# Another order of the first stages: normalised rows and first projections among the modulation quarters

**Trace summary.** How to read it: one execution, slowest core, us unless ns; L and a number is a source line. 1 busy time by engine, 2 the same in 40 slices (tenths; PEclk the granted TensorE clock), 3 DMA queues, 4 the chain that set the end, 5 groups by cost and what they waited for, 6 DMA issues and landing times.

```text
span 1597.2 us, 29461 instructions; the slowest of 8 cores (1591.6 to 1597.2 us)
## 1 busy us (share of the span) xinstructions
PE 1493.1 (93%) x9624; PEld 825.2 (52%) x9624; DVE 957.6 (60%) x1848; ACT 855.1 (54%) x1773; POOL 171.2 (11%) x287
## 2 busy tenths in 40 slices
PE   1699999999999999998979999999999999999995
PEld 0266666454554545544436666644564454554552
DVE  1354345974746675764776444388564666666686
ACT  2723336765665637356474333576575574545754
POOL 4011111100000000001111111030000000000000
PEclk9999999999999999999999999999999999999998
DMA  9779995915055672736845798593424646174243
GB/s 205 134 121 145 156 171 91 165 30 106 14 132 120 113 152 29 158 78 137 149 79 101 129 176 152 109 145 67 67 54 80 172 79 157 31 157 107 80 93 132
DMA packets 131524, 182.69 MB, mean 114 GB/s; under 512 B 11952, under 2 KB 59056, under 8 KB 131120
## 3 DMA queue, kind: packets, MB, share of 16 engines
q0 software_dynamic: 59968, 94.91, 40.8%
q1 hardware_dynamic: 71408, 85.89, 18.1%
HBM read 206.18 MB, written 47.19 MB: 159 GB/s over the span
## 4 chain that ended last, share of the span: by engine, by line
PE 81%; DVE 7%; DMA 4%; ACT 4%; issue 3%; DVEq 0%; SPq 0%; ACTq 0%
PE ps L468 15%; PE ps L580 13%; PE ps L559 8%; PE ps L571 7%; PE ps L656 6%; PE ps L484 5%; PE ps L548 5%; PE ps L631 3%; DMA XT<-xT 3%; PE ps L469 2%; PE ps L617 2%; PE ps L616 2%; PE ps L581 2%; PE ps L657 2%; DMA st<-FST 2%
## 5 line engine op out<-in xcount | busy, mean ns | idle before, releaser
L580 PE MATMUL ps<-WB,HT 128*128 128x512 bf16 x1120 | 269.1, 380 | 13.4 <-DVE AR L1290 7.2
L468 PE MATMUL ps<-HT,WA 128*128 128x512 bf16 (+1 forms) x1176 | 241.8, 347 | 8.4 <-ACT HT L762 8.4
L1170 DVE SCALAR_TENSOR_TENSOR XT<-ps,MOD,XT 128x512 f32<-128x512 f32 (+1 forms) x240 | 151.3, 658 | 85.4 <-PE ps L561 41.7
L580 PEld LDWEIGHTS ps<-WB,HT 128*128 128x128 bf16 x1120 | 108.5, 98 | 145.8 <-issue 19.6
L1122 DVE TENSOR_TENSOR WB<-ps,FST 128x512 bf16<-128x512 f32 (+1 forms) x96 | 57.6, 603 | 189.5 <-ACT FST L778 187.2
L468 PEld LDWEIGHTS ps<-HT,WA 128*128 128x128 bf16 x1176 | 113.8, 98 | 107.3 <-issue 13.9
L778 ACT ACTIVATE FST<-ps 128x512 f32<-128x512 f32 (+1 forms) x96 | 50.3, 525 | 210.4 <-PE ps L469 201.4
L559 PE MATMUL ps<-AR 128*128 128x512 bf16 (+1 forms) x720 | 137.9, 343 | 2.6 <-ACT TB L877 2.6
L571 PE MATMUL ps<-HT,WA 128*128 128x512 bf16 (+1 forms) x672 | 135.5, 343 | 1.7 <-DVE AR L1290 1.7
L1326 DVE SCALAR_TENSOR_TENSOR FST<-FST,COLS,ps 128x512 f32<-128x512 f32 x128 | 87.9, 744 | 24.4 <-DMA st<-FST 12.6
L559 PEld LDWEIGHTS ps<-AR 128*128 128x128 bf16 x720 | 69.9, 98 | 62.9 <-issue 5.2
(11 more groups left out here) (239 smaller groups left out, 2744.0 us busy)
## 6 DMA issues: line engine op xcount, KB each, us to landing
st<-FST SPq DMA_DIRECT2D x160, 256.0 KB, 2.9
WA<-cwin POOLq DMA_DIRECT2D x68, 256.0 KB, 6.1
WB<-rwvg POOLq DMA_DIRECT2D x16, 1024.0 KB, 13.2
AR<-WB SPq DMA_DIRECT2D x128, 90.0 KB, 6.9
ADA<-adaw POOLq DMA_DIRECT2D x32, 256.0 KB, 7.8
FST<-adaw POOLq DMA_DIRECT2D x32, 256.0 KB, 7.2
AR<-cwout POOLq DMA_DIRECT2D x16, 512.0 KB, 32.2
WA<-rwqk POOLq DMA_DIRECT2D x32, 256.0 KB, 5.8
```

Of the source, the lines that this page charges most:

```text
L468: e.matmul(pa[:, :n], lhsT=w[:, kt, :], rhs=HT[:, kt, t0:t0 + n], start=(kt == 0), stop=False)
L580: e.matmul(pv[:], lhsT=HT[:, kt, t * 128:(t + 1) * 128], rhs=wv[:, kt, :], start=(kt == 0), stop=False)
L1170: e.scalar_tensor_tensor(out=XT[:, ft, t0:t0 + n], in0=pbank(key)[:, :n], scalar=MODS[l][:, 16 + ft, cond_of(bi):cond_of(bi) + 1], in1=XT[ ...
```

**Old kernel.**

| | us |
|---|---|
| time, median of 3 runs | 1596.68 (1595.5 to 1597.68) |
| profiled execution, its own time | 1598.69 |
| its span, core 0 (slowest of 1591.6 to 1597.2) | 1597.2 |
| TensorE busy | 1493.1 (93%) |
| VectorE busy | 957.6 (60%) |
| ScalarE busy | 855.1 (54%) |

**Task.**

```python
def adaln(cond, w, b):
    m = jax.nn.silu(cond) @ w + b
    return jnp.split(m, 3, axis=-1)
...
def conv_mixer(h, w_in, dw, dw_b, ln_g, ln_b, w_out):
    a, b, g = jnp.split(h @ w_in, 3, axis=-1)
    u = a * jax.nn.sigmoid(b)
    u = lax.conv_general_dilated(
        u, dw[:, None, :].astype(u.dtype), window_strides=(1,),
        padding=[(CONV_K // 2, CONV_K // 2)],
        dimension_numbers=('NWC', 'WIO', 'NWC'),
        feature_group_count=D_INNER) + dw_b
    u = jax.nn.silu(layer_norm(u, ln_g, ln_b))
    return (u * jax.nn.silu(g)) @ w_out
...
    for i in range(DEPTH):
        j = i // N_MIXERS
        sh_p, sc_p, gt_p = adaln(c_ctx[None, None, :], ada_w[i], ada_b[i])
        sh_s, sc_s, gt_s = adaln(c[:, None, :], ada_w[i], ada_b[i])
        hp = rms_norm(xp, norm_g[i]) * (1.0 + sc_p) + sh_p
        hs = rms_norm(xs, norm_g[i]) * (1.0 + sc_s) + sh_s
        if i % N_MIXERS == 0:
            op = conv_mixer(hp, ...)
            os_ = conv_mixer(hs, ...)
        else:
            op, s_ctx = retention_mixer(hp, ..., None, None)
            os_, _ = retention_mixer(hs, ..., state_ret[:, j], rope)
        xp = xp + gt_p * op
        xs = xs + gt_s * os_
```

**Patch.** x is loaded in four pieces per block, each with a semaphore, and the third block is asked for once the last modulation quarter is in. The parameters come in two parts, the second behind x. The weights of projection tiles 0 and 1 are asked for between the second and third modulation quarter, the taps in two parts once x is in. TensorE multiplies each pair of slices of block 1 with the weights of tiles 0 and 1 as soon as they are made, and six slices of block 2 with those of tile 0, ahead of the last modulation quarter. VectorE takes half of the squares of blocks 2 and 3. The rest of the projections of tiles 0 to 3 come in another order (`FIRST`), and the first PSUM banks are given by a list.

```diff
-        x_in = [Count(nc, f"x_in{k}", 16) for k in range(3)]
+        x_in = [[Count(nc, f"x_in{b}{k}", 16) for k in range(4)] for b in BI]
...
-        AB = PAIR0 + [(ct, bi) for ct in range(2, 16) for bi in BI]
+        FIRST = [(0, 0), (1, 0), (0, 1), (1, 1), (2, 0), (2, 1), (0, 2), (1, 2), (3, 0), (3, 1), (2, 2), (3, 2)]
+        START_RING = {("a", 0, 0): (0,), ("b", 0, 0): (1,), ("a", 1, 0): (2,), ("b", 1, 0): (3,), ("a", 0, 1): (5,), ("b", 0, 1): (4,), ("a", 1, 1): (6,), ("b", 1, 1): (7,)}
+
+        def ab_order(l):
+            return FIRST + [(ct, bi) for ct in range(4, 16) for bi in BI] if l == 0 else PAIR0 + [(ct, bi) for ct in range(2, 16) for bi in BI]
+
+        def ab_ring(l, name, ct, bi):
+            return START_RING.get((name, ct, bi), CONV) if l == 0 else CONV
+
+        def last_of_tf(l, kt, bi):
+
+            order = SCALES0 if l == 0 else [(k, b) for b in BI for k in range(8)]
+            earlier = [(b, k) for k, b in order[:order.index((kt, bi))] if k % 4 == kt % 4]
+            return earlier[-1] if earlier else None
+
+        SCALES0 = [(k, 0) for k in range(6)] + [(k, 1) for k in range(6)] + [(6, 0), (7, 0), (6, 1), (7, 1)] + [(k, 2) for k in range(8)]
...
-                pm = claim(("mod", l, ot), ring=ALL if l == 2 and ot < 16 else CONV if l or ot >= 16 else TAIL)
+                pm = claim(("mod", l, ot), ring=ALL if l == 2 and ot < 16 else CONV if l or ot >= 16 else (6, 7))
...
+            def first_products(cts, kt, bi):
+
+                t0, n = BLKS[bi]
+                q.wait_ge(act_done, ("ht", 0, bi, kt))
+                for ct in cts:
+                    for w_, name in ((0, "a"), (1, "b")):
+                        pa = claim((name, 0, ct, bi), ring=ab_ring(0, name, ct, bi)) if kt == 0 else ps[banks.where[(name, 0, ct, bi)]]
+                        q.wait_ge(ab_in(0, ct), ("ab", 0, ct))
+                        product = e.matmul(pa[:, :n], lhsT=ab_weights(0, ct, w_)[:, kt, :], rhs=HT[:, kt, t0:t0 + n], start=(kt == 0), stop=(kt == 7))
+                        if kt == 7:
+                            product.then_inc(*pe_done.mark((name, 0, ct, bi)))
...
-            for kt in range(8):
-                if kt == 4:
-                    rms_sums(0, 1)
-                mod_group(0, 8 + kt)
-                mod_group(0, kt)
+            for k in range(4):
+                if k == 2:
+                    for kt in range(4):
+                        rms_sum(0, kt, 1)
+                for kt in (2 * k, 2 * k + 1):
+                    mod_group(0, 8 + kt)
+                    mod_group(0, kt)
+                for kt in (2 * k, 2 * k + 1):
+                    first_products((0, 1), kt, 0)
+                if k == 2:
+                    for kt in range(4, 8):
+                        rms_sum(0, kt, 1)
+                if k >= 2:
+                    for kt in range(0 if k == 2 else 6, 6 if k == 2 else 8):
+                        first_products((0,), kt, 1)
+            conv_ab(0, 1, 1)
+            for ct, bi in FIRST[4:]:
+                conv_ab(0, ct, bi)
+                if (ct, bi) == (2, 0):
+                    rms_sums(0, 2)
...
-            rms_block(0, 0)
-            rms_block(0, 1)
             for kt in range(8):
+                rms_square(0, kt, 0)
+            rms_rs(0, 0)
+            for kt in range(8):
+                if kt == 4:
+                    rms_square(0, 0, 1)
+                    rms_square(0, 2, 1)
+                if kt == 6:
+                    rms_square(0, 4, 1)
+                    rms_square(0, 6, 1)
+                    rms_rs(0, 1)
+                    for k in range(6):
+                        rms_ht(0, k, 1)
                 rms_ht(0, kt, 0)
+            for kt in (6, 7):
+                rms_ht(0, kt, 1)
+            conv_sigmoid(0, 0, 0)
+            conv_sigmoid(0, 1, 0)
+            conv_sigmoid(0, 0, 1)
+            conv_sigmoid(0, 1, 1)
+            for kt in range(0, 8, 2):
+                rms_square(0, kt, 2)
+            rms_rs(0, 2)
+            for kt in range(8):
+                rms_ht(0, kt, 2)
+            for ct, bi in FIRST[4:]:
+                conv_sigmoid(0, ct, bi)
...
+            def first_square(bi, kt):
+
+                t0, n = BLKS[bi]
+                q.wait_ge(x_in[bi][kt // 2], "x")
+                q.wait_ge(pe_done, ("sqmm", 0, bi, kt - 4) if kt >= 4 else ("sqmm", 0, bi - 1, kt + 4))
+                e.tensor_tensor(out=TB[kt % 4][:, :n], in0=XT[:, kt, t0:t0 + n], in1=XT[:, kt, t0:t0 + n], op=ALU.mult).then_inc(*dve_done.mark(("sq", 0, bi, kt)))
...
-            q.wait_ge(prm_in, "prm")
-            e.tensor_copy(out=IDB[:], in_=prm("ident")).then_inc(*dve_done.mark("idb"))
-            e.tensor_copy(out=BAND[:], in_=prm("band")).then_inc(*dve_done.mark("band"))
+            q.wait_ge(prm_in[0], "prm")
             for kt in range(8):
+                if kt == 4:
+                    first_square(1, 1)
+                    first_square(1, 3)
+                if kt == 6:
+                    first_square(1, 5)
+                    first_square(1, 7)
+                    for k in range(6):
+                        rms_scale(0, k, 1)
                 mod_add(0, 8 + kt)
                 first_scale(kt)
                 mod_add(0, kt)
                 rms_scale(0, kt, 0)
+            q.wait_ge(prm_in[1], "prm")
+            e.tensor_copy(out=IDB[:], in_=prm("ident")).then_inc(*dve_done.mark("idb"))
+            e.tensor_copy(out=BAND[:], in_=prm("band")).then_inc(*dve_done.mark("band"))
+            for kt in (6, 7):
+                rms_scale(0, kt, 1)
+            q.wait_ge(pool_done, ("up0", 0))
+            conv_u(0, 0, 0)
+            conv_u(0, 1, 0)
+            conv_u(0, 0, 1)
+            conv_u(0, 1, 1)
+            for kt in range(1, 8, 2):
+                first_square(2, kt)
+            for kt in range(8):
+                rms_scale(0, kt, 2)
+            for ct, bi in FIRST[4:]:
+                conv_u(0, ct, bi)
+                if bi == 2:
+                    conv_pads(0, ct)
+                if (ct, bi) in ((3, 1), (3, 2)):
+                    for g in range(4):
+                        conv_band(0, bi - 1, g)
...
+                if l == 0:
+                    q.wait_ge(x_in[2][3], "x")
+                for k, (a, b) in enumerate(((0, 4), (4, 16))):
+                    e.dma_start(out=TAPS[:, a * 320:b * 320], in_=cdw_d[j, :, a * 320:b * 320], max_dma_last_dim=4096).then_inc(*taps_in[k].mark(l))
...
+                if k == 2:
+                    conv_wab(0, 0, 0)
+                    conv_wab(0, 0, 1)
...
-            e.dma_start(out=PRM[:], in_=prm_d[:]).then_inc(*prm_in.mark("prm"))
             e.dma_start(out=CONDT[:], in_=cond_d[:]).then_inc(*cond_in.mark("cond"))
+            cut = POFF["dpos"][0]
+            e.dma_start(out=PRM[:, 0:cut], in_=prm_d[:, 0:cut]).then_inc(*prm_in[0].mark("prm"))
             for bi, (t0, n) in enumerate(BLKS):
                 if bi == 2:
-                    q.wait_ge(ada0_in[1], "w")
-                e.dma_start(out=XT[:, :, t0:t0 + n], in_=xT_d[:, 8 * t0:8 * (t0 + n)].rearrange("p (k t) -> p k t", k=8)).then_inc(*x_in[bi].mark("x"))
+                    q.wait_ge(ada0_in[3], "w")
+                for k in range(4):
+                    at = xT_d[:, 8 * t0 + 2 * k * n:8 * t0 + (2 * k + 2) * n].rearrange("p (k t) -> p k t", k=2)
+                    e.dma_start(out=XT[:, 2 * k:2 * k + 2, t0:t0 + n], in_=at).then_inc(*x_in[bi][k].mark("x"))
+            e.dma_start(out=PRM[:, cut:], in_=prm_d[:, cut:]).then_inc(*prm_in[1].mark("prm"))
```

More of the change, by code:

```diff
@@ L336, in build_program @@
         pool_done = Count(nc, "pool_done")
-        prm_in = Count(nc, "prm_in", 16)
+        prm_in = [Count(nc, f"prm_in{k}", 16) for k in range(2)]
         cond_in = Count(nc, "cond_in", 16)
-        x_in = [Count(nc, f"x_in{k}", 16) for k in range(3)]
+        x_in = [[Count(nc, f"x_in{b}{k}", 16) for k in range(4)] for b in BI]
         ada0_in = [Count(nc, f"ada0_in{k}", 16) for k in range(4)]
@@ L348, in build_program @@
         wo_in = [Count(nc, f"wo_in{k}", 16) for k in range(2)]
-        taps_in = Count(nc, "taps_in", 16)
+        taps_in = [Count(nc, f"taps_in{k}", 16) for k in range(2)]
         u8_in = [Count(nc, f"u8_in{k}", 16) for k in range(2)]
@@ L355, in build_program @@
         y_out = [Count(nc, f"y_out{k}", 16) for k in range(4)]
-        counts = [pe_done, act_done, dve_done, pool_done, prm_in, cond_in, *wo_in, wo3_in, *wx_in, *wg_in, *cwo_in, rope_in, taps_in, *u8_in, *c_in,
-                  *x_in, *ada0_in, *wa_in, *wb_in, *ada_in, *ext_in, *st_out[0], *st_out[1], *y_out]
+        counts = [pe_done, act_done, dve_done, pool_done, *prm_in, cond_in, *wo_in, wo3_in, *wx_in, *wg_in, *cwo_in, rope_in, *taps_in, *u8_in, *c_in,
+                  *x_in[0], *x_in[1], *x_in[2], *ada0_in, *wa_in, *wb_in, *ada_in, *ext_in, *st_out[0], *st_out[1], *y_out]
         banks = Banks()
@@ L367, in build_program, with square_by @@
```

(59 more changed lines are left out.)

**Estimate beforehand.** Transfers were taken to bound the kernel up to about 71 us, TensorE behind that. Early products 7.8 us, less 1 for the start, plus 1 to 2 for restarts, less 1 for block 3: about 7.5 us gained, 1589 us (1582 to 1596).

**Effect.** The edit hardly moved the run time (+0.21%).

The changed kernel is slightly slower. Its median is 1600.35 us (from 1597.53 us, 19 runs) against 1597.14 us (from 1594.69 us, 19 runs); the ratio is 1.0021, with a 95% interval of 1.0014 to 1.0027, so about 3.3 us more. The slowest of the 19 runs of either kernel lie above 1860 us; these are disturbed runs, in which the cores of one die or of both show a lower clock, and the ratio leaves them out. The profiled execution took 1598.73 us; its slowest core is now core 3 (span 1597.2 us).

What follows compares the result with a forecast made beforehand.

Steps and rivals of the forecast that it cites:

- scale, shift, needs some 3 us more, so TensorE is dense from 57 us: First-layer start: last quarter lands near 54 us, dependent work takes some 3 us, dense start about 1 us later than before.
- What the early products are worth: Ahead of TensorE's dense start: 36 products of 512 columns already done, 0.216 us each, worth 7.8 us.
- slow restarts: TensorE ahead of the first depthwise product: slow restarts go away, gaining 1 to 2 us.
- The cost of the transfers: Casting queue: projection weights (1.05 MB, 7 us) ahead of the last two quarters; dense start about 1 us later.
- The wait for the third block: TensorE's 1.90 us wait for block 3's rows stays or grows by 1 or 2 us; 1 us charged.
- The rival named in advance: Last quarter lands at 58 us or later, block 3 and taps late, depthwise product past 102 us: 1600 us; slower, chance 0.06.

Runs made afterwards that it cites:

- the kernel with both quarters ahead: Changed kernel with the last modulation quarter ahead of block 2's slices and the second ahead of the first products; 1595.65 us, ratio 0.9986 to the kernel before.

**Why the prediction was wrong.**

**The main cause.** TensorE reached the last quarter of the first layer's modulation weights late, not because the quarter landed late but because of where its instructions stood. On the mean of the eight cores it landed at 53.0 us (47.9 before) and its first product ran at 63.6 us (49.2 before). Ahead of it stand twelve products of block 2. They need that block's squares summed, its norm made and its slices scaled, and the first of them runs at 60.10 us on core 3. With the last quarter, and block 1's last two slices, moved ahead of block 2's slices on TensorE, VectorE and ScalarE, the quarter landed at 53.5 us, the first depthwise product started 6.2 us earlier (95.43 against 101.62 us) and the kernel took 1595.82 us, ratio 0.9991 to the kernel before (0.9981 to 1.0001) where the change has 1.0021 (1.0014 to 1.0027). With this order mended the change costs nothing that can be measured. A landing that really moved did little: with the third block of x asked for early again, the quarter landed 3.9 us later than in the changed kernel (56.9 us) and its first product ran 0.8 us later (64.4 us).

**The step that failed: "scale, shift, needs some 3 us more, so TensorE is dense from 57 us".** The prediction put the landing near 54 us, and it was 52.8 on core 3. The 3 us were right too, counted from the quarter's first group: 64.13 us to the dense run at 66.90. What was wrong is that the groups would run at the landing. The prediction let the dependent work start at once, as if each piece of work ran when its own data are in. In the trace each engine takes its work in program order, and the new program alternates between waits of different kinds: weights of the projections until 38.26 us, with the second quarter behind them (40.77 us); block 2's sums, with the third quarter behind them (48.59 us); block 2's slices, with the fourth behind them (64.13 us). The waits added up. The Trainium skill states this of ScalarE and VectorE in "TensorE: Matmul & The Clock Gate", section "Architectural detail: the array is 16× 32×32, not 1× 128×128": their queues are strictly first in, first out, and TensorE only pulls weight loads ahead. The trace agrees, with 11.3 us between landing and use on core 3.

**What the early products are worth was about right.** The prediction had 36 products of 512 columns done by the dense start, 7.8 us of work at full clock. They were done by then. The stretch from the dense start to the depthwise product fell from 42.3 to 35.1 us on the mean of the cores, 7.2 us. By the prediction's terms (7.8 for the products, 1 to 2 for slow restarts, less 1 for the third block) it would have been some 34 us; that it was 1 us longer is less than the wait for the depthwise product's own transfer, told below. But the dense start moved from 56.7 to 66.5 us, 9.8 us where 1 was forecast.

**The cost of the transfers was forecast in place, too small in size.** The weights of the first two projection tiles now share the queue ahead of the last two quarters, and the prediction charged 1 us at the dense start for it. In the kernel with the change's transfers and the old order of work, these weights delayed the landing by the 7 us that the prediction gave them: 53.7 us, and 46.7 with their place put back. It took 1599.64 us (ratio 1.0014, 1.0004 to 1.0023): TensorE waited 5.44 us for the last quarter on core 0, and the depthwise product came 1.40 us later than before. With the weights put back it took 1596.11 us (ratio 0.9993, 0.9984 to 1.0002) and that product came at 97.10 instead of 100.43 us. So the weights' place costs 3.3 us in the old order, and the other changes of the transfers hid 1.9 us of it. "DMA: Bandwidth & Descriptors" of the Trainium skill, section "Issuing engines are not separate DMA queues", says that all transfers run on the same 16 DMA engines and interleave. The trace agrees: their share is 1.02 to 1.09 from 20 to 60 us on core 3, and the third block, asked for early on the sync queue, delayed the last quarter on the GpSimd queue by 3.9 us.

**The wait for the third block grew by 1.1 us, the size that was forecast, but for another reason.** The prediction put it down to the later request. The wait is 3.03 us in the changed kernel and 1.90 us before. With the block asked for early again it stayed 3.03 us, and the kernel took 1601.29 us (ratio 1.0017, 1.0008 to 1.0027). The later request cost nothing that could be measured. ScalarE takes the block's squares at 75.20 us on core 3, behind a sigmoid for tile 1 over block 2, while the block is in at 62.6 us.

**The slow restarts did not go away.** The prediction booked 1 to 2 us for them. In the changed kernel the granted clock on core 3 was 0.81, 0.68 and 0.85 in the windows from 50, 60 and 80 us, so a part of each window ran at 1.2 GHz, the lower of the two levels, and not at 2.4. Before, it was 0.62 and 0.87 on that core in the windows from 50 and 60 us, and 1.00 from 80. TensorE had waited 3.63 us ahead of the products at 60.10 us and 3.03 us ahead of those at 85.99 us. After the second wait two groups of seven products of 256 columns took 1.62 and 1.70 us where one at full clock takes 0.93: about 1.5 us. The granted clock does not show every slow product: the eight at 43.52 us took 3.57 us, some 0.45 each against 0.216 in the dense run, in a window whose clock reads 1.00. Why stays open.

**One wait was left out.** The depthwise product now waits for the transfer that feeds it, 1.61 us on core 3, 0.67 to 2.27 us over the cores and 1.5 us on their mean; before it did not wait. The projections of the third block, which complete its input, moved closer to it: 15.8 us ahead of it instead of 20.8.

**The rival named in advance** gave the right time, 1600 us, for another reason: a landing of the last quarter at 58 us or later, and a third block and taps too late. The landing was at 52.8 us on core 3. The depthwise product waited neither for the taps, which had landed at 76.2 us, nor for a late third block, as the early request for it showed. That its time came out is luck.

**The account**, at the first depthwise product, mean of eight cores against the kernel before: new transfers without the new place of the weights, 1.9 us earlier; the weights' place, 3.3 us later; the new order of work 1.2 us later. Sum 2.6 us later, and the kernel is 3.3 us slower. The new order's 1.2 us is in itself 6.2 us lost by the last quarter's place and 5.0 us won by the rest, the early products above all. These steps were taken one after another; the changed kernel with the weights put back was not run, so what their place costs in the new order is not known.

The mended order does not bring the forecast back. With it the depthwise product comes 3.6 us earlier than before, not 7.5, as only 24 products are done ahead of the dense start, which is at 58.7 us; and the stretch behind it is 36.8 us.

**What to carry to other kernels.**

Work moved ahead into waiting time must not stand in front of the step that ends the waiting: on an engine that runs in program order, list what each early piece waits for, and put behind it only what becomes ready later. A landing time alone doesn't give the start of the work that needs it; follow the program order of every engine on the way. While the DMA engines are full, a transfer asked for earlier delays those behind it. Here it did so by about its own duration: 1.05 MB on the casting queue delayed the last quarter by 7.0 us (6.7 us per MB), 1.05 MB on the sync queue by 3.9 us (3.7 us per MB). So ask first for what the longest chain of work hangs on.

**What the runs showed that was not expected.**

In the two kernels with the last quarter's place mended, part of the lead goes again right after the depthwise product. With only the last quarter moved it shrinks from 3.6 us to 2.8 us by 110 us, on the mean of the cores. TensorE stops in the middle of a modulation group, behind its fifth product, and the profile shows nothing it waits for. The timeline of the kernel with both quarters ahead, core 3:

```profile
94.28 5.83 PE L515 MATMUL ps<-AR 128*128 128x160 bf16 x80 [1.19 <-DMA AR<-WB]
99.96 0.27 PE L461 MATMUL ps<-SCT,ADA 128*128 128x2 bf16 x5
102.93 0.20 PE L461 MATMUL ps<-SCT,ADA 128*128 128x2 bf16 x2 [2.70 <-issue]
```

The stop stands at the same instruction on six of eight cores with only the last quarter moved, for 0.24 to 2.16 us and 0.8 us on the mean of all eight, and on four of eight in this kernel. In the kernels before and after there is none there. The queues of the same core from 99 to 101 us (packets, MB, share of the 16 engines) have a packet of the instruction queue:

```profile
q8 instruction: 1, 0.02, 3.1%
```

On each of the ten cores with a stop, a packet of this queue starts between 98.8 and 102.6 us, and the stop ends 2.3 to 3.2 us after the packet's start: here 100.4 and 102.93 us. On the six cores without a stop the packet starts earlier, between 96.7 and 97.4 us. In the changed kernel it starts between 95.1 and 100.0 us, but TensorE comes to this place only at 109 us on core 3. So the stop looks like a wait for instructions: a faster start reaches them before they are there. It is read from the traces of these executions; no run tested it, and why the packet comes later on some cores is not known.

What stays open: why the other transfer changes won 1.9 us, and whether the changed kernel would gain from the weights' old place.
